# Diagonal blocks of the turned inverse: four ScalarE copies per chunk instead of a masked GpSimd product, from the third chunk on

## The chip, the cores and the metric

One Trainium2 chip. The program runs on 8 cores at once, each with its own part of the sequence and no exchange between them. The metric is the time on the device, in microseconds, of the slowest of the eight cores.

## The reference

One layer of a hybrid decoder: an input projection, an RG-LRU group and a gated-delta-net group beside it, an output projection and a SwiGLU feed-forward part, everything in float32. What matters here is the chunked gated delta rule, with 4 heads of 128:

```python
kkt = jnp.einsum("bhnid,bhnjd->bhnij", kb, k) * decay
A = jnp.eye(C) + jnp.where(strict, kkt, 0.0)
rhs = jnp.concatenate([v * beta[..., None], kb * jnp.exp(gc)[..., None]], axis=-1)
sol = triangular_solve(A, rhs, left_side=True, lower=True, unit_diagonal=True)
u, w = sol[..., :DV], sol[..., DV:]
...
def step(S, inp):
    qk_n, u_n, w_n, qd_n, kt_n, gl_n = inp
    v_new = u_n - jnp.einsum("bhcd,bhde->bhce", w_n, S)
    o = jnp.einsum("bhcd,bhde->bhce", qd_n, S) + jnp.einsum("bhij,bhje->bhie", qk_n, v_new)
    S = S * gl_n[..., None, None] + jnp.einsum("bhcd,bhce->bhde", kt_n, v_new)
    return S, o
```

The state S goes from chunk to chunk, so the chunks run one after another, and each needs the inverse of its unit triangular matrix A.

## The kernel before, in words

A core holds 1024 prompt tokens and 8 sample tokens. The work is staged: loading and splitting the input (0 to about 60 us of the span), the large projections (to about 200 us), the loop over chunks (about 207 to 298 us), the output projection, and the feed-forward part, which keeps TensorE busy from about 310 us to the end. Every engine runs a program written out in order, and semaphores tie the five programs together. There is no scheduler: an instruction behind a waiting one waits too.

The loop over chunks is `for t in range(1, NC)` with NC = 8 chunks of 128 tokens, in the programs of TensorE, VectorE, ScalarE and GpSimd. It carries the state through chunk t while it inverts the matrix of chunk t + 1:

- The 32 x 32 diagonal blocks of all matrices were inverted ahead of the loop. They lie packed in `d_all` (plain) and `d_turned` (transposed within each block); both are 128 partitions x chunk x head x 32. The second part of `d_turned`, chunks 3 to 8, is transposed by VectorE just ahead of the loop (L1691).
- `start_inverse(t)` on GpSimd spreads the blocks of `d_all` to the diagonal of `inverse(t)` (a part of `uu`) and zeros everywhere else, as a product with a mask of 0 and 1 (`block_diagonal`, L446).
- `turned_blocks(t)` does the same from `d_turned` to `d0`, a single buffer for all chunks. It waits for `mp_mm`, until TensorE has read `d0` for the chunk before.
- `block_rows(t)` on TensorE (L773) multiplies `inverse(t)` and `d0`. It waits for `d0_done` and for the second `take` of the chunk before. `keep_below(t)` on VectorE (L1583) masks the product to `mp`.
- `substitute(t, s)` on TensorE (L788), for s = 0, 1, 2, fills the blocks below the diagonal. After s = 0 VectorE subtracts (`first_rows`, L1589), after s = 1 and 2 ScalarE writes the rows (`take`, L1234).
- `key_state` (L800), `right_side` (L1603), `solve` (L812), `copy_z` (L1243), `state_change` (L823) and `update_state` (L1612) carry the state. `key_tail` and `scale_values` (both L1211) scale transposed keys and values.

Other work is laid into the loop: small projections (L742), query convolutions on VectorE (`convolve_queries`, L1637 and L1640, chunks t = 1 to 4), the last RG-LRU block (gates L701 and L1095, scan L1468, convolution L1405 and its first tap L1055 on ScalarE), and a little elimination of 8 x 8 matrices on GpSimd at t = 2 (L436, L439).

In one pass t of the loop TensorE runs `key_state(t)`, `substitute(t, 2)`, `turn_keys(t + 1)`, `block_rows(t + 1)`, `solve(t)`, `turn_values(t + 1)`, `substitute(t + 1, 0)`, small projections, `state_change(t)`, `substitute(t + 1, 1)`. ScalarE runs `take(t, 2)`, `key_tail(t + 1)`, `copy_z(t)`, `scale_values(t + 1)`, `take(t + 1, 1)`, and some of the other work between and behind these. VectorE runs `right_side(t)`, `keep_below(t + 1)`, the query convolution, `first_rows(t + 1)`, other work, `update_state(t)`. GpSimd runs `start_inverse(t + 1)` and then `turned_blocks(t + 2)`.

Of the kernel before, what the change touches and what calls it, by code (L numbers as in the profile page):

```python
# [16 lines left out]
ACT = mybir.ActivationFunctionType  # L17
# [10 lines left out]
NC = SEQ // P  # L28
# [20 lines left out]
BL = 32  # L49
NB = P // BL  # L50
# [78 lines left out]
def build(nc, i, o, scratch):  # L129
# [64 lines left out]
    d_all, d_turned = (E(n, [P, NC, H, BL]) for n in ("d_all", "d_turned"))  # L194

    plain = []
    for at, n in ((ring_at, 8), (ht_at, 8), (kv_at, 4), (kv_at + (4 * H * WC + 31) // 32 * 32, 4), (early_at, 4)):
# [5 lines left out]
    vp, rhs, z_, mp, d0, vp_s, rhs_s, z_s, st = (  # L203
        E(name, [P, H, P]) for name in ("vp", "rhs", "z_new", "mp", "d0", "vp_s", "rhs_s", "z_new_s", "st"))
# [49 lines left out]
    d_out, ts_in, d_turn = (S(n) for n in ("d_out", "ts_in", "d_turn"))  # L254
# [5 lines left out]
    k_tr, v_tr, mp_mm, x_mm, tmp_mm, z_mm, ds_mm = (  # L260
        S(n) for n in ("k_tr", "v_tr", "mp_mm", "x_mm", "tmp_mm", "z_mm", "ds_mm"))
    kt_done, vp_done, d0_done, tri_done, ti_done, x23_done, rhs_done, z_done, s_zero, s_done, ss_done, ss_in = (
        S(n) for n in ("kt_done", "vp_done", "d0_done", "tri_done", "ti_done", "x23_done", "rhs_done", "z_done",
                       "s_zero", "s_done", "ss_done", "ss_in"))
# [37 lines left out]
    D_PARTS = (slice(0, 2), slice(2, NC))  # L302
# [9 lines left out]
    def four(b, n=P, m=P):  # L312

        return psum[0:n, b, :].rearrange("p (h m) -> p h m", m=P)[:, :, 0:m]
# [42 lines left out]
    def rows(t):  # L357
        return P if t else LS
# [16 lines left out]
    def inverse(t):  # L375
        return uu[:, t - 1] if t else ts[:, :, :]
# [72 lines left out]
    with nc.Block() as block:  # L449
# [550 lines left out]
        def _(eng):  # L1000
# [97 lines left out]
            def gate_decay(j, *parts):  # L1098

                if 0 in parts:  # L1100
                    eng.wait_ge(rg_tanh, 6 * j + 6)
                    eng.activation(rb_t[:, :], rb_r[:, :], ACT.Tanh, scale=rg_calc[:, 2, j:j + 1],
                                   bias=rg_calc[:, 2, j:j + 1]).then_inc(rg_t, 1)
                    eng.wait_ge(rg_t, j + 1)
                    eng.activation(rb_r[:, :], rb_r[:, :], ACT.Exp, scale=rg_calc[:, 3, j:j + 1],
                                   bias=rg_calc[:, 3, j:j + 1])
                if 1 in parts:
                    eng.activation(rb_t[:, :], rb_t[:, :], ACT.Sqrt, scale=0.25).then_inc(rg_sq, 1)
# [106 lines left out]
            def key_tail(t):  # L1215
                eng.wait_ge(tables, 2)
                eng.wait_ge(k_tr, turned_at[t] + 1)
                if t > 2:
                    eng.wait_ge(ds_mm, H * (carried_at[t - 2] + 1))
                elif t == 0:  # L1220
                    eng.wait_ge(z_mm, H)
                scaled_rows(turned_keys(t), 2 if t else 6, rows(t), col(ft, t)).then_inc(kt_done, 1)

            def scale_values(t):
                eng.wait_ge(v_tr, turned_at[t] + 1)
                if t > 1:
                    eng.wait_ge(rhs_done, H * (solved_at[t - 1] + 1))
                scaled_rows(vp if t else vp_s, 2 if t else 6, rows(t), col(sv, t)).then_inc(vp_done, 1)

            def take(t, s):  # L1230

                n, first = (3 - s) * BL, (s + 1) * BL
                eng.wait_ge(x_mm, 3 * (t - 1) + s + 1)
                eng.activation(inverse(t)[0:n, :, first:], four(3, n)[:, :, first:], ACT.Copy,  # L1234
                               scale=-1.0).then_inc(x23_done, 1)

            def copy_z(t):
                n = rows(t)
                if t > 1:
                    eng.wait_ge(ds_mm, H * (carried_at[t - 1] + 1))  # L1240
                eng.wait_ge(z_mm, H * (solved_at[t] + 1))
                for half in range(2):
                    eng.activation((z_ if t else z_s)[0:n, 2 * half:2 * half + 2, :],  # L1243
                                   four(5 if t else 6, n)[:, 2 * half:2 * half + 2, :], ACT.Copy).then_inc(z_done, 1)
# [26 lines left out]
            def last_tanh(n, q):  # L1271
                gate_tanh(R - 1, n, (q,))

            for t in range(1, NC):
                take(t, 2)
                key_tail(t + 1)
                if t == 5:
                    gate_decay(3, 0)
                if t == 6:
                    gate_decay(3, 1)  # L1280
                if t in GATES_IN:
                    last_tanh(*GATES_IN[t][0])
                if t == 7:
                    square_queries(0)
                if t == 5:
                    key_tail(0)
                copy_z(t)
                scale_values(t + 1)
                if t == 5:
                    scale_values(0)  # L1290
                if t in GATES_IN:
                    last_tanh(*GATES_IN[t][1])
                for u in QUERIES[t]:
                    finish_query(TILES[u][1])
                take(t + 1, 1)
                if t == 1:
                    first_tap(11)
                if t in GATES_IN:
                    last_tanh(*GATES_IN[t][2])
                if t == 6:  # L1300
                    copy_z(0)
                if t in (2, 4):
                    finish_pair(4 if t == 2 else 5)
# [25 lines left out]
            for f in range(FT):  # L1329
                b = f % 2  # L1330
# [467 lines left out]
        def _(eng):  # L1798
# [83 lines left out]
            for n, cs in ((P, slice(0, NC)), (LS, slice(NC, MT))):  # L1882
                eng.tensor_tensor(ft[0:n, cs, :], kscale[0:n, cs, :], edec[0:n, 1, cs, :], ALU.mult)
                ins = eng.tensor_scalar(ne[0:n, cs, :], edec[0:n, 0, cs, :], -1.0, None, ALU.mult)
# [9 lines left out]
            def turned_blocks(t):  # L1894
                eng.wait_ge(d_turn, 1 if t - 1 < D_PARTS[0].stop else 2)
                eng.wait_ge(mp_mm, t - 1)
                block_diagonal(eng, d0[:, :, :], d_turned, t).then_inc(d0_done, 1)
# [16 lines left out]
            keep_state(11)  # L1914
            for t in range(1, NC):
                start_inverse(t + 1)
                if t + 2 <= NC:
                    turned_blocks(t + 2)
                if t in (1, 2):
                    query_rows(t - 1)  # L1920
                if t == 1:
                    finish_rg(2)
                if t == 2:
                    unit(xt8, LS, sol8)
                    eng.wait_ge(a8_in, 16)
                    eng.wait_ge(sol, SOL)
                    for j in range(LS - 1):
                        eliminate(eng, xt8, acomp8, xtmp, 0, j + 1, j, sol8, 2 + 2 * j)
                if t == 7:
                    finish_rg(3)  # L1930
                    eng.wait_ge(rg_fin, 4 * R)
                    eng.wait_ge(sm_out, R // 2)
                    eng.tensor_tensor(y_own[:, :, :], y_own[:, :, :], h_own[:, :, :], ALU.mult).then_inc(rgm_done, 1)
# [108 lines left out]
```

## Time and profile before

| | before |
|---|---|
| device time of the slowest core, median of 3 runs | 450.77 us (449.22, 450.77, 501.68) |
| the profiled execution's own time | 450.31 us |
| its span on the slowest core (core 3) | 448.5 us (444.6 to 448.5 over the cores) |
| TensorE busy | 419.2 us, 93% |
| VectorE busy | 235.7 us, 53% |
| ScalarE busy | 176.6 us, 39% |
| GpSimd busy | 78.0 us, 17% |

The run of 501.68 us is a disturbed one, so the profiled execution is held against the other two, whose mean is 450.0 us. The profiled time is 1.8 us longer than the span of its slowest core. In the timeline each row has the start, the duration from the first start to the last end of its instructions, and in brackets how long the engine was idle before it and what ended that. In the chain of work a row has the start, the time that the step holds the chain, and the engine and line. A granted clock of 1.00 is TensorE at 2.4 GHz, 0.50 at 1.2 GHz.

### The profile page before, as it was taken

Reading aid. Unit: us, or ns where it says so; the run is one execution under the profiler, and the core shown is the slowest. Engines: PE = TensorE matmul, PEld = TensorE weight load, DVE = VectorE, ACT = ScalarE, POOL = GpSimd, SP = SyncE. Lnnn points to the kernel's source line nnn. Section 1 sums busy time; section 2 is a strip of 40 time slices with the busy share of each in tenths; the row PEclk is TensorE's granted clock in tenths of the full one; section 3 lists DMA queues with packets and bytes.
Section 4 is the critical chain, followed back from the end, with each engine's and each line's share of the span. In section 5 each row is a group of like instructions: output and inputs, shape, how many; then the busy total and the mean of one; then the engine's idle time right before and its main releaser. Section 6 shows DMA issues by size and latency. Waiting matters only on the chain.

```text
span 448.5 us, 7927 instructions; the slowest of 8 cores (444.6 to 448.5 us)
## 1 busy us (share of the span) xinstructions
PE 419.2 (93%) x3160; PEld 397.7 (89%) x3160; DVE 235.7 (53%) x459; ACT 176.6 (39%) x396; POOL 78.0 (17%) x129
## 2 busy tenths in 40 slices
PE   0999999999999999999989979799999999999993
PEld 0998898879998999999878868789999999999993
DVE  1891597427895789997887545754211111110002
ACT  4961576478315812723544586323200000011110
POOL 1323029000110430014264232320000000000000
PEclk9999989999999999999999989899999999999998
DMA  7852010100120242238703960469989888800001
GB/s 201 264 195 95 0 50 0 48 31 18 51 68 6 67 143 94 94 82 250 258 0 130 289 200 1 189 233 316 312 326 285 274 299 292 248 1 0 1 1 50
DMA packets 29252, 61.23 MB, mean 137 GB/s; under 512 B 12448, under 2 KB 14752, under 8 KB 29216
## 3 DMA queue, kind: packets, MB, share of 16 engines
q1 hardware_dynamic: 29216, 60.73, 42.2%
q8 instruction: 25, 0.41, 0.4%
q14 instruction: 11, 0.09, 0.1%
HBM read 58.53 MB, written 2.19 MB: 135 GB/s over the span
## 4 chain that ended last, share of the span: by engine, by line
PE 83%; DVE 8%; ACT 3%; issue 3%; DMA 2%; POOLq 0%; POOL 0%; DVEq 0%; SPq 0%; ACTq 0%
PE psum L971 18%; PE psum L124 9%; PE psum L988 9%; PE psum L125 9%; PE psum L126 9%; PE psum L742 4%; PE psum L701 3%; PE psum L879 3%; PE psum L800 2%; PE psum L788 2%; PE psum L748 2%; DMA xs<-in_x_t 2%; PE psum L674 2%; PE psum L773 2%; PE psum L686 1%
## 5 line engine op out<-in xcount | busy, mean ns | idle before, releaser
L124 PE MATMUL psum<-ht,w_hi 128*128 128x344 f32 x288 | 101.8, 354 | 11.4 <-DVE w_lo L1357 11.4
L125 PE MATMUL psum<-ht,w_hi 128*128 128x344 f32 x288 | 93.4, 324 | 0.0
L126 PE MATMUL psum<-ht,w_lo 128*128 128x344 f32 x288 | 93.4, 324 | 0.0
L971 PE MATMUL psum<-hfs,plain 128*128 128x136 f32 x704 | 81.9, 279 | 0.0
L971 PEld LDWEIGHTS psum<-hfs,plain 128*128 128x128 f32 x704 | 81.7, 190 | 0.0
L124 PEld LDWEIGHTS psum<-ht,w_hi 128*128 128x128 f32 x288 | 55.5, 193 | 14.9 <-issue 13.3
L125 PEld LDWEIGHTS psum<-ht,w_hi 128*128 128x128 f32 x288 | 55.5, 193 | 3.1 <-issue 1.9
L126 PEld LDWEIGHTS psum<-ht,w_lo 128*128 128x128 f32 x288 | 55.4, 192 | 0.0
L1778 DVE TENSOR_TENSOR gu<-psum,rs_own 128x272 f32<-128x272 f32 x22 | 9.7, 441 | 63.4 <-PE psum L971 63.4
L988 PE MATMUL psum<-hh,plain 128*128 128x136 f32 x352 | 42.1, 279 | 0.0
L988 PEld LDWEIGHTS psum<-hh,plain 128*128 128x128 f32 x352 | 41.4, 190 | 0.0
L1334 ACT ACTIVATE sg<-gu 128x136 f32<-128x136 f32 x22 | 7.0, 317 | 71.8 <-DVE gu L1778 71.8
L1754 DVE TENSOR_TENSOR xo<-xo,psum 128x136 f32<-128x136 f32 x16 | 4.7, 295 | 47.1 <-PE psum L988 39.2
L742 PE MATMUL psum<-xq,plain 128*128 128x140 f32 x192 | 24.4, 284 | 0.0
L742 PEld LDWEIGHTS psum<-xq,plain 128*128 128x128 f32 x192 | 23.4, 190 | 0.0
L1405 DVE SCALAR_TENSOR_TENSOR rb_xc<-raw,conv_w,rb_xc 128x1035 f32<-128x1035 f32 x12 | 17.4, 1450 | 5.3 <-ACT rb_xc L1055 5.2
L1405 DVE SCALAR_TENSOR_TENSOR kk<-raw,conv_w,kk 128x1035 f32<-128x1035 f32 x12 | 15.6, 1297 | 7.4 <-ACT kk L1058 7.2
L1830 POOL COPY states<-raw 128x3 f32<-128x3 f32 x12 | 4.3, 359 | 84.8 <-DVE raw L1396 84.8
L446 POOL TENSOR_TENSOR uu<-cst,d_all 128x512 f32<-128x512 f32 x8 | 10.3, 1292 | 45.4 <-PE psum L773 45.4
L788 PEld LDWEIGHTS psum<-uu,mp 128*96 128x96 f32 (+2 forms) x192 | 13.5, 141 | 5.0 <-issue 1.9
L788 PE MATMUL psum<-uu,mp 128*96 128x96 f32 (+2 forms) x192 | 16.0, 228 | 1.9 <-DVE uu L1589 1.5
L701 PE MATMUL psum<-rb_xc,rg_w 128*128 128x346 f32 (+1 forms) x48 | 17.0, 457 | 0.0
(244 smaller groups left out, 684.6 us busy)
## 6 DMA issues: line engine op xcount, KB each, us to landing
plain<-in_w SPq DMA_DIRECT2D x86, 512.0 KB, 5.8
w_raw<-in_w SPq DMA_DIRECT2D x10, 512.0 KB, 3.7
xs<-in_x_t SPq DMA_DIRECT2D x8, 516.0 KB, 7.2
w_raw<-in_w SPq DMA_DIRECT2D x2, 384.0 KB, 8.7
xo<-in_x_t SPq DMA_DIRECT2D x1, 544.0 KB, 8.4
out_y<-hf SPq DMA_DIRECT2D x2, 272.0 KB, 2.7
rg_w<-in_rg_w SPq DMA_DIRECT2D x1, 512.0 KB, 5.8
scratch_a<-uu SPq DMA_DIRECT2D x32, 16.0 KB
```

The source lines that it names most:

```text
L124: pe.matmul(out, w_hi, x_hi, start=start, stop=False)
L125: pe.matmul(out, w_hi, x_lo, start=False, stop=False)
L126: return pe.matmul(out, w_lo, x_hi, start=False, stop=stop)
L446: return eng.tensor_tensor(by_block(out), by_block(over(diag, P)), compact[:, t - 1, :, :].unsqueeze(2).to_broadcast([P, H, NB, BL]), ALU. ...
L701: eng.matmul(psum[:, gate_bank(j, n, q), 0:m], rg_w[:, j, q, :], rb_xc[:, a:a + m], start=True, stop=True).then_inc(gate_mm, 1)
L742: mm = eng.matmul(small_bank(u), plain[home(u)][:, f, :], xq[:, f, :], start=f == 0, stop=f == KT - 1)
L788: mm = eng.matmul(psum[0:n, 3, h * P + first:(h + 1) * P], mp[:, h, 0:n], inverse(t)[:, h, first:], start=True, stop=True)
L879: mm = eng.matmul(bank(b, P, NO), plain[home(u)][:, f, :], mixs[f], start=f == 0, stop=f == KT - 1)
L971: mm = eng.matmul(bank(2 * (f % 2) + q, P, NO), plain[home(u)][:, d, :], hfs[:, d, :], start=d == 0, stop=d == KT - 1)
L988: mm = eng.matmul(bank(4 + d % 2, P, NO), plain[home(u)][:, n % KT, :], hh[:, f, :], start=f == 0, stop=f == FT - 1)
L1405: eng.scalar_tensor_tensor(out=dst, in0=raw[u % 2][:, q:q + WC], scalar=taps(u, q), in1=dst, op0=ALU.mult, op1=ALU.add).then_inc(conv, 1)
L1778: eng.tensor_tensor(gu[b][:, :, :], psum[:, 2 * b:2 * b + 2, 0:NO], rs_own[:, :].unsqueeze(1).to_broadcast([P, 2, NO]), ALU.mult).then_inc ...
```

## The change

The filling of `d0` for chunks 3 to 8 goes from GpSimd to ScalarE. ScalarE gets a function that waits for the same two semaphores and then copies the four 32 x 32 blocks (for 4 heads at once, 32 partitions x 128 elements a piece) from `d_turned` to the diagonal of `d0`; the zeros off the diagonal, which the products for chunks 1 and 2 have written, stay. It is called behind `take(t + 1, 1)` at t = 1 to 6. Chunks 1 and 2 keep the masked product, on VectorE and GpSimd.

```diff
@@ ScalarE program
+            def turned_blocks(t):
+
+                eng.wait_ge(d_turn, 1 if t - 1 < D_PARTS[0].stop else 2)
+                eng.wait_ge(mp_mm, t - 1)
+                for b in range(NB):
+                    at = slice(b * BL, (b + 1) * BL)
+                    ins = eng.activation(d0[at, :, at], d_turned[at, t - 1, :, :], ACT.Copy)
+                ins.then_inc(d0_done, 1)
+
...
                 take(t + 1, 1)
+                if t + 2 <= NC:
+                    turned_blocks(t + 2)
                 if t == 1:
                     first_tap(11)
@@ GpSimd program
             for t in range(1, NC):
                 start_inverse(t + 1)
-                if t + 2 <= NC:
-                    turned_blocks(t + 2)
                 if t in (1, 2):
                     query_rows(t - 1)
```

On ScalarE, from the end of pass t = 1 into pass t = 2, the difference of the two programs reads as follows. The 64x4x64 row is `take(2, 1)`, L1055 the first tap of the last RG-LRU convolution, the 32x4x32 row `take(2, 2)`, and `d_162` is `d0`.

```order
 L1200 ACTIVATE qq<-qq 128x139
 L1234 ACTIVATE uu<-psum 64x4x64
+L1243 ACTIVATE d_162<-d_turned 32x4x32 x4
 L1055 ACTIVATE rb_xc<-raw_112,rg_par,conv_w 128x1035
 L1234 ACTIVATE uu<-psum 32x4x32
 L1211 ACTIVATE kt_157<-psum,ft 128x128 x4
```

Four copies now stand between the two `take` of chunk 2, ahead of the first tap.

On ScalarE, at the end of pass t = 4 and the start of pass t = 5 (a tanh of the gates L1095, a silu of `z_own` L1206, `take(5, 2)`, `key_tail(6)`), before:

```order
L1200 ACTIVATE qq<-qq 128x139
L1234 ACTIVATE uu<-psum 64x4x64
L1095 ACTIVATE rb_i<-psum,rg_calc 128x343
L1206 ACTIVATE z_own<-z_own 128x272
L1234 ACTIVATE uu<-psum 32x4x32
L1211 ACTIVATE kt_156<-psum,ft 128x128 x4
```

and in the changed program:

```order
L1200 ACTIVATE qq<-qq 128x139
L1234 ACTIVATE uu<-psum 64x4x64
L1243 ACTIVATE d_162<-d_turned 32x4x32 x4
L1095 ACTIVATE rb_i<-psum,rg_calc 128x343
L1206 ACTIVATE z_own<-z_own 128x272
L1234 ACTIVATE uu<-psum 32x4x32
L1211 ACTIVATE kt_156<-psum,ft 128x128 x4
```

The copies stand ahead of two other instructions here, all of them ahead of `take(5, 2)`.

On GpSimd, in passes t = 1 and 2 (`start_inverse` writes `uu`, L1907 and L1908 are small copies of query rows), before:

```order
L446 TENSOR_TENSOR uu<-cst,d_all 128x512
L446 TENSOR_TENSOR d_162<-cst,d_turned 128x512
L1907 COPY states<-qx 128x2x3
L1908 COPY states<-qx 128x2x3
L1848 COPY st_h<-rb_i 128x1
L1849 COPY st_h<-rb_i 128x1
L1850 COPY h_own<-rb_i 128x128
L1851 COPY h_own<-rb_i 128x8
L446 TENSOR_TENSOR uu<-cst,d_all 128x512
L446 TENSOR_TENSOR d_162<-cst,d_turned 128x512
```

and in the changed program, where lines behind ScalarE's new function have numbers higher by 11:

```order
L446 TENSOR_TENSOR uu<-cst,d_all 128x512
L1918 COPY states<-qx 128x2x3
L1919 COPY states<-qx 128x2x3
L1859 COPY st_h<-rb_i 128x1
L1860 COPY st_h<-rb_i 128x1
L1861 COPY h_own<-rb_i 128x128
L1862 COPY h_own<-rb_i 128x8
L446 TENSOR_TENSOR uu<-cst,d_all 128x512
```

One product of two per pass is gone, and what stood behind it follows `start_inverse` directly. The programs of TensorE, VectorE and the DMA queue are the same as before.

## Rows read from the trace of the kernel before

**Rows 1.** Chain of work that ended last, passes t = 1 and t = 2.

```profile
219.34 1.27 DVE qq L1640
...
220.64 0.37 DVE qq L1640
...
225.10 1.26 PE psum L800 x8
...
229.79 1.28 DVE qq L1640
...
235.16 1.26 PE psum L800 x8
```

**Rows 2.** Instructions of line L446 by form: durations in ns, minimum, median, maximum.

```profile
L446 POOL TENSOR_TENSOR d<-cst,d_turned x7: 1269/1283/2267, 209.6 to 272.8; 128x512 f32<-128x512 f32 x7
```

**Rows 3.** Timeline of GpSimd, t = 1 and t = 2.

```profile
219.18 1.27 POOL L446 TENSOR_TENSOR d<-cst,d_turned 128x512 f32<-128x512 f32 x1
...
229.61 1.28 POOL L446 TENSOR_TENSOR d<-cst,d_turned 128x512 f32<-128x512 f32 x1
```

**Rows 4.** Timeline of TensorE, `substitute(2, 1)` and `substitute(3, 1)`.

```profile
223.01 0.68 PE L788 MATMUL psum<-uu,mp 128*64 128x64 f32 x8
...
233.45 0.68 PE L788 MATMUL psum<-uu,mp 128*64 128x64 f32 x8
```

**Rows 5.** Timeline of ScalarE, `take(2, 1)` to `take(2, 2)`.

```profile
223.73 0.38 ACT L1234 ACTIVATE uu<-psum 64x256 f32<-64x256 f32 x1 [1.59 <-PE psum L788]
...
224.93 1.25 ACT L1055 ACTIVATE rb_xc<-raw,rg_par,conv_w 128x1035 f32<-128x1035 f32 x1 [0.82 <-DVE rb_i L1468]
...
226.77 0.27 ACT L1234 ACTIVATE uu<-psum 32x128 f32<-32x128 f32 x1 [0.59 <-PE psum L788]
```

**Rows 6.** Timeline of ScalarE, three instructions in a row at t = 3.

```profile
237.48 0.43 ACT L1206 ACTIVATE z_own<-z_own 128x272 f32<-128x272 f32 x1 [2.93 <-DVE z_own L1628]
...
237.81 0.25 ACT L1234 ACTIVATE uu<-psum 32x128 f32<-32x128 f32 x1
...
237.97 1.09 ACT L1211 ACTIVATE kt<-psum,ft 128x128 f32<-128x128 f32 x4
```

**Rows 7.** Instructions of line L1211, `key_tail`, durations in ns.

```profile
L1211 ACT ACTIVATE kt<-psum,ft x32: 342/368/379, 206.4 to 280.2; 128x128 f32<-128x128 f32 x32
```

**Rows 8.** Busy time by stretch, core 3 (sum over PE, PEld, DVE, ACT, POOL), t = 3 and 4.

```profile
240.00:250.00 10.00, 10.00 (x87) 8.81 (x86) 5.89 (x14) 5.22 (x16) 2.28 (x3) 1.00 0.73 238
250.00:260.00 10.00, 10.00 (x89) 8.96 (x88) 6.26 (x16) 5.49 (x18) 2.31 (x3) 1.00 1.00 302
```

**Rows 9.** Timeline of VectorE, `update_state(3)`.

```profile
245.37 1.12 DVE L1612 SCALAR_TENSOR_TENSOR st<-st,edec,psum 128x128 f32<-128x128 f32 x4 [2.04 <-PE psum L823]
```

**Rows 10.** Timeline of ScalarE, `take(4, 2)`, then `take(5, 2)` and `key_tail(6)`.

```profile
248.03 0.27 ACT L1234 ACTIVATE uu<-psum 32x128 f32<-32x128 f32 x1 [0.64 <-PE psum L788]
...
258.26 0.27 ACT L1234 ACTIVATE uu<-psum 32x128 f32<-32x128 f32 x1 [0.33 <-PE psum L788]
...
258.90 1.14 ACT L1211 ACTIVATE kt<-psum,ft 128x128 f32<-128x128 f32 x4 [0.37 <-PE psum L748]
```

**Rows 11.** Timeline of TensorE, core 3, t = 5, to `key_state(6)`.

```profile
264.88 1.01 PE L748 MATMUL psum<-cst,vv 128*8 128x128 f32 x4 [2.66 <-ACT uu L1211]
...
268.44 1.16 PE L800 MATMUL psum<-st,kk 128*128 128x128 f32 x8
```

**Rows 12.** Timeline of ScalarE, `take(6, 2)` and `copy_z(0)`.

```profile
270.00 0.27 ACT L1234 ACTIVATE uu<-psum 32x128 f32<-32x128 f32 x1 [1.08 <-PE psum L788]
...
277.32 0.64 ACT L1243 ACTIVATE z_new_s<-psum 8x256 f32<-8x256 f32 x2 [0.59 <-PE psum L812]
```

**Rows 13.** Timeline of TensorE, core 6, the instructions of rows 11.

```profile
264.00 0.60 PE L748 MATMUL psum<-cst,vv 128*8 128x128 f32 x4 [2.66 <-ACT uu L1211]
...
266.03 1.17 PE L800 MATMUL psum<-st,kk 128*128 128x128 f32 x8
```

**Rows 14.** Busy time of one stretch, core 3; the value behind POOL's is the clock.

```profile
265.00:266.00 1.00, 1.00 (x6) 0.78 (x5) 0.00 (x0) 1.00 (x6) 0.00 (x0) 0.50 0.09 33
```

## The prediction

> **What bounds the kernel now.** I read the page first, for the shares: TensorE is busy for 93% of the span, so a microsecond counts only where TensorE waits. I then read the chain of work that ended last from 205 to 300 us, where the change acts, to see who holds each pass of the chunk loop, and the timeline of each engine for the same stretch, to see how much room lies beside it. The loop has three regimes:
>
> - Passes t = 1 and 2 (217 to 238 us) hang on VectorE. The chain goes from `block_rows` through `keep_below`, the query convolution (L1637, then three L1640), `first_rows` and some RG-LRU work to `update_state`, and back to TensorE at `key_state` (L800). Of the three L1640, which have the same shape, the first holds the chain for 1.27 and 1.28 us, and one of the others for 0.37 us [rows 1]. The first one begins 0.16 and 0.18 us after GpSimd began its product to `d0`, which takes 1.27 and 1.28 us there [rows 3]: it ends 0.16 and 0.18 us after that product does (219.34 + 1.27 against 219.18 + 1.27). So VectorE stands still while GpSimd's `d0` product runs, 0.90 us in each pass.
> - Passes 3 and 4 (238 to 259 us) are TensorE's own: it is busy for all of both stretches [rows 8], and VectorE waits 2.04 us for TensorE before `update_state(3)` [rows 9]. The same stall of L1640 is there, and costs nothing.
> - Pass 5 hangs on ScalarE, from `key_tail(6)` at 258.90 us [rows 10] through tanh, a table load, an exp and a scaling, until TensorE goes on at 264.88 us after 2.66 us of idling [rows 11]. Passes 6 and 7 hang on TensorE and then on VectorE's scan, and GpSimd's `d0` product is not beside that scan.
>
> Behind the loop TensorE works nearly without a gap, and never waits for weights, so what the loop gains or loses moves the end by as much.
>
> **What is removed.** Six GpSimd products of 1.28 us ([rows 2]; the seventh, for chunk 2, stays). As work of GpSimd they are worth nothing: `start_inverse`, which TensorE does need, stands ahead of them, and there is much idle time behind. Their worth is the stall above. At t = 1 and 2 it is on the chain: 2 x 0.90 = 1.80 us at most. I take 0.80 each. GpSimd's two small copies of query rows now follow `start_inverse` directly and read SBUF as well, so they may hold the first L1640 for part of their 0.3 us; 0.60 each is the low bound. At t = 3 and 4 the gain is hidden behind TensorE. At t = 5 it was the other way round (the `d0` product of 2.27 us is the one that waited [rows 2]), and at t = 6 VectorE works from PSUM beside it: nothing.
>
> The Trainium skill, "SBUF — State Buffer", section "SBUF: two separate sides", has a rule for this: VectorE, in an instruction with two SBUF inputs or in a two-port mode, and a GpSimd instruction that reads SBUF exclude each other for a whole instruction, and ScalarE has a port of its own. By that rule the trace agrees, with 1.27 us against 0.37 us, and the copies on ScalarE would hold nobody up.
>
> What limits the gain is the next to be late. TensorE's `substitute(2, 1)` ends at 223.69 us, 1.41 us ahead of `key_state(2)` at 225.10, and `substitute(3, 1)` at 234.13, 1.03 us ahead of 235.16 [rows 1, 4]. Both leave room for 0.8 us (the second one moves with the first pass's gain).
>
> **What is added.** Four ScalarE copies of 32 x 128 elements per pass, SBUF to SBUF. The trace has no such instruction, so I bound it. The nearest below is `take(t, 2)`: same output shape, from PSUM, 0.25 us long, and the next instruction begins 0.16 us after it [rows 6]; four would hold the engine for 0.64 us. Above stands the scaling L1211, 128 elements wide: four of them span 1.14 us at 0.37 us each, so one every 0.26 us [rows 7, 10], four 1.03 us. From SBUF there is the silu of 272 elements, with the next start 0.33 us later [rows 6]; the difference to `take` is 0.17 us for 144 elements, which leaves about 0.18 us for 128. I take 4 x 0.19 = 0.75 us, nearer to the low end, because a plain copy has no scale operand to fetch, as `take` has none. Neither semaphore that the function waits for can be late: both are passed a microsecond or more before.
>
> What 0.75 us of ScalarE costs in each pass, where instructions in a row overlap by 0.10 us (237.48 + 0.43 against 237.81 [rows 6]), so that each idle time holds 0.10 us more than it shows:
>
> - t = 1: between the two `take` of chunk 2 ScalarE idles for 0.82 + 0.59 us around the first tap [rows 5], with the overlap 1.51. If all else comes 0.80 us earlier, 0.71 us are left. Cost 0.75 - 0.71 = 0.04.
> - t = 2: 2.93 us of idling [rows 6]. Cost 0.
> - t = 3: the pieces push the tanh of the gates and then `take(4, 2)`, for which `block_rows(5)` waits on a TensorE that is otherwise never idle. The room is 0.64 + 0.10 = 0.74 us [rows 10]. Cost 0.01.
> - t = 4: the room ahead of `take(5, 2)` is 0.43 us [rows 10]. `block_rows(6)` comes 0.32 us late, but all of that lies ahead of the 2.66 us for which TensorE waits for ScalarE [rows 11]. `key_tail(6)`, where ScalarE's own stretch begins, has 0.37 us more, 0.90 with the overlaps. Cost 0.
> - t = 5: room 1.18 us, and t = 6: 0.69 us ahead of `copy_z(0)` [rows 12], with more behind it. Cost 0.
>
> **The sum.** -0.80 - 0.80 + 0.04 + 0.01 = -1.55 us against the profiled execution's 450.31 us: 448.8 us. That execution lies 0.3 us above the mean of the two undisturbed runs (450.0) and 0.5 us below the median that is shown, so the median of undisturbed runs after should be 448.5 to 448.8. With pieces of 1.03 us in all the costs are 0.32 (t = 1), 0.29 (t = 3) and 0.13 (t = 4), and the sum is -0.86: 449.4. With 0.64 us and the full 1.80 us it is 448.5, and with gains of 0.60 each and 0.75 us of pieces 449.1.
>
> **The rivals.**
>
> *ScalarE becomes the bound; slower.* The pieces' starts may not overlap at all: 4 x 0.368 = 1.47 us [rows 7]. Then t = 1 loses 0.76 of its 0.80, t = 3 costs 0.73, t = 4 0.57 and t = 5 0.29: 0.75 us slower in sum, 451.1 us. It decides from about 1.28 us per four pieces (0.32 each), where the losses are as large as the 1.60 us. Against it: no row of ScalarE shows instructions that don't overlap. Chance 0.10.
>
> The Trainium skill, "ScalarE: Activation LUTs", section "Rules for kernel authors", speaks for this rival: it budgets some 0.3 us per ACTIVATE (with a pointer as bias) and 0.83 ns per element. By that rule four pieces are 1.62 us, an estimate, and the time would be about 451.7 us. The trace has `take` at 0.25 us for 128 elements, below that, without the pointer.
>
> *The stall moves and does not go.* Something else holds L1640 for as long, for instance `start_inverse` in GpSimd's hands a bit longer with the copies behind it, or the gain is waited away at TensorE. Then the pieces alone remain, which the room holds: 450.3 us. For it speaks only that L1637 in front is itself stretched, by `start_inverse`, which stays. Chance 0.13.
>
> *TensorE's clock falls once less, or once more.* After the 2.66 us of idling the granted clock of core 3 is 0.50 (1.2 GHz) [rows 14], and from there to `key_state(6)` it takes 3.56 us [rows 11]. Core 6 idles as long, keeps 1.00, and takes 2.03 us [rows 13]. Such a fall costs 1.53 us, and which core has one differs. One less on the slowest core: 448.8 - 1.5 = 447.3, chance 0.12 (the change takes idle time from TensorE). One more: 450.3, chance 0.08.
>
> **How the numbers follow.** The forecast itself, with its own range of 448.0 to 449.6, has 0.57, the rivals 0.10, 0.13, 0.12 and 0.08. The range reaches down to the lost fall of the clock and up past the two cases at 450.3, and leaves out the slower rival: 447.0 to 450.8 us. None of the cases comes near 2% (9 us), which is about what a measurement of this kernel can tell from no change: within 2% 0.97, faster 0.02, slower 0.01.
>
> **What would show it.** In the changed profile L1640 should show no duration near 1.27 us at t = 1 and 2, and three of them should span about 1.15 us, not 2.06. The four copies should hold ScalarE for 0.64 to 1.03 us. From L773 of t = 1 to L773 of t = 3 the loop should be 1.5 us shorter, and unchanged from there to the end, but for a fall of the clock. GpSimd should be busy for 6 x 1.28 = 7.7 us less. The forecast is wrong if the first L1640 stays long, or if TensorE idles ahead of `block_rows(5)` by more than 0.3 us.

## The result, and the profile after

| | before | after |
|---|---|---|
| median of 20 runs, us | 450.70 | 449.31 |
| ratio of the two, with its 95% interval | | 0.9972 [0.9961, 0.9983] |
| profiled execution, its own time, us | 450.31 | 449.37 |
| span of the slowest core, us | 448.5 (core 3) | 447.6 (core 1) |
| mean of the eight cores' spans in the profiled execution, us | 446.4 | 445.1 |
| GpSimd busy, us | 78.0 | 69.5 |
| ScalarE busy, us | 176.6 | 182.6 |

The change gains 0.28%, some 1.3 us. In some runs the cores of one die, or of both, show a lower clock and the time is 470 us or more; ratios and mean spans, here and below, leave these runs out, and medians do not, so that the one median of 472.29 us below says nothing. The time is near the forecast, 448.8 us, but the next views show that it is not made up of the forecast's terms.

The first view is the chain of work that ended last, core 1 of the kernel after, passes t = 1 and 2 (columns as in [rows 1]; L1651 is the old L1640, and L800 is `key_state`).

```profile
218.81 0.37 DVE qq L1651
...
219.21 0.37 DVE qq L1651
...
223.47 0.29 ACT d L1243
...
223.77 0.31 ACT d L1243
...
224.09 0.31 ACT d L1243
...
224.41 0.30 ACT d L1243
...
224.74 1.19 ACT rb_xc L1055
...
228.90 0.38 DVE qq L1651
...
233.38 1.26 PE psum L800 x8
```

The first query product holds the chain for 0.37 us where it held it for 1.27 [rows 1]: the stall of 0.90 us is gone in both passes, in full. GpSimd's two small copies, for which I had deducted 0.10 us, take nothing from it. GpSimd is busy for 8.5 us less, where the forecast had 6 x 1.28 = 7.7; the product at t = 5 had taken 2.25 us (the one of 2.27 us in [rows 2], which the forecast took for it, is that for chunk 2, which stays). But the four copies are now on the chain of pass 1. The timeline of ScalarE of the same core shows what they hold:

```profile
223.19 0.38 ACT L1234 ACTIVATE uu<-psum 64x256 f32<-64x256 f32 x1 [1.60 <-PE psum L788]
...
223.47 1.25 ACT L1243 ACTIVATE d<-d_turned 32x128 f32<-32x128 f32 x4
...
224.74 1.25 ACT L1055 ACTIVATE rb_xc<-raw,rg_par,conv_w 128x1035 f32<-128x1035 f32 x1
...
245.08 1.25 ACT L1243 ACTIVATE d<-d_turned 32x128 f32<-32x128 f32 x4
...
246.35 0.55 ACT L1095 ACTIVATE rb_r<-psum,rg_calc 128x346 f32<-128x346 f32 x1
```

From the first copy to the next other instruction it is 1.27 us, and the copies start 0.32 us apart. The forecast took 0.75 us, with 1.03 us as its upper bound. The consequences are at `block_rows` (L773) on TensorE. This is the timeline of core 4 of the kernel after, where the clock never fell in the loop:

```profile
214.73 1.10 PE L773 MATMUL psum<-d,uu 128*128 128x96 f32 x8
...
224.82 1.10 PE L773 MATMUL psum<-d,uu 128*128 128x96 f32 x8 [0.41 <-ACT uu L1234]
...
234.94 1.10 PE L773 MATMUL psum<-d,uu 128*128 128x96 f32 x8 [0.82 <-ACT uu L1234]
...
245.71 1.10 PE L773 MATMUL psum<-d,uu 128*128 128x96 f32 x8 [0.39 <-ACT uu L1234]
...
256.77 1.10 PE L773 MATMUL psum<-d,uu 128*128 128x96 f32 x8 [0.70 <-ACT uu L1234]
...
266.72 1.10 PE L773 MATMUL psum<-d,uu 128*128 128x96 f32 x8
...
275.39 1.10 PE L773 MATMUL psum<-d,uu 128*128 128x96 f32 x8
```

and this the same of core 6 of the kernel before, which had no fall of the clock in the loop either:

```profile
215.87 1.10 PE L773 MATMUL psum<-d,uu 128*128 128x96 f32 x8
...
226.32 1.10 PE L773 MATMUL psum<-d,uu 128*128 128x96 f32 x8
...
237.33 1.10 PE L773 MATMUL psum<-d,uu 128*128 128x96 f32 x8 [0.82 <-ACT uu L1234]
...
247.57 1.10 PE L773 MATMUL psum<-d,uu 128*128 128x96 f32 x8
...
257.80 1.10 PE L773 MATMUL psum<-d,uu 128*128 128x96 f32 x8
...
268.02 1.10 PE L773 MATMUL psum<-d,uu 128*128 128x96 f32 x8
...
276.79 1.10 PE L773 MATMUL psum<-d,uu 128*128 128x96 f32 x8
```

The differences of neighbouring starts are the lengths of the passes, and they are the ruler for all that follows. On cores without a fall of the clock they repeat within some 0.03 us, in every kernel. "Loop" is from the first `block_rows`, 9.50 us ahead of that of pass 1 on most cores, to the last.

| pass | before | after | difference |
|---|---|---|---|
| 1 | 10.45 | 10.09 | -0.36 |
| 2 | 11.01 | 10.12 | -0.89 |
| 3 | 10.24 | 10.77 | +0.53 |
| 4 | 10.23 | 11.06 | +0.83 |
| 5 | 10.22 | 9.95 | -0.27 |
| 6 | 8.77 | 8.67 | -0.10 |
| loop | 70.42 | 70.16 | -0.26 |

TensorE used to be busy without a break in passes 3 and 4 [rows 8]. Now it waits 0.39 and 0.70 us for `take`, and the loop gives back all but 0.26 us of the 1.8 us that VectorE gained. So about 1 us of the measured gain has another origin.

The list of cores of the kernel after (the first column is the span, the second the mean granted clock) points to it:

```profile
core 1: 447.6 us, clock 0.985
core 2: 442.7 us, clock 0.992
core 3: 446.0 us, clock 0.988
core 4: 443.1 us, clock 0.992
```

and so do two stretches of the busy times by stretch, core 4 of the kernel after and then core 3 of the kernel before (the value behind POOL's is the granted clock):

```profile
260.00:270.00 10.00, 7.75 (x71) 6.56 (x70) 4.80 (x15) 9.76 (x28) 1.28 (x1) 1.00 0.05 18
285.00:290.00 5.00, 5.00 (x45) 4.51 (x45) 2.69 (x13) 1.78 (x11) 0.03 (x1) 1.00 0.39 122
```

```profile
260.00:270.00 10.00, 7.34 (x59) 6.50 (x58) 4.18 (x8) 7.61 (x19) 3.37 (x2) 0.83 0.48 152
285.00:290.00 5.00, 2.73 (x31) 2.55 (x32) 2.96 (x8) 0.64 (x2) 2.18 (x6) 0.87 1.00 396
```

TensorE's clock falls to 1.2 GHz for 3 to 4 us behind an idle stretch on some cores, and does not on others. There are three such places: around 225 us, behind the wait for `key_state(2)`; at 260 to 270 us, in pass 5; and at 285 to 295 us, behind pass 7. In the kernel before, a fall makes passes 1 and 2 together 0.9 us longer, pass 5 11.74 us long instead of 10.22, and the stretch from the last `block_rows` to the output projection 19.29 us instead of 17.65 (18.2 to 18.3 where it comes late). In the kernel after, a fall makes pass 5 11.24 us long instead of 9.95. In the profiled execution of before, 2, 5 and 8 of the eight cores had a fall at the three places; after, 0, 5 and 3. By those prices that is 2.4 us per core before and 1.5 us after. The slowest core, which sets the time, has two falls in both executions: core 3 before and core 1 after, both in pass 5 and behind pass 7. Its 0.9 us come from a loop that is 0.38 us shorter and from a start of the loop 0.56 us earlier. This was a reading of one execution of each, and the experiments had to test it.

### The profile page after: what moved, and what is told of

The parts are those of the page before. It is cut to its first block, busy times and chain, and to the rows that moved or that the text cites. A ratio compares the mean times of both kernels' runs of the same rounds, so it can differ in the third digit from the quotient of the medians.

```text
span 447.6 us, 7945 instructions; the slowest of 8 cores (442.7 to 447.6 us)
## 1 busy us (share of the span) xinstructions
PE 419.2 (94%) x3160; PEld 397.2 (89%) x3160; DVE 232.5 (52%) x459; ACT 182.6 (41%) x420; POOL 69.5 (16%) x123
## 4 chain that ended last, share of the span: by engine, by line
PE 82%; DVE 7%; ACT 4%; issue 3%; DMA 2%; POOLq 0%; POOL 0%; DVEq 0%; SPq 0%; ACTq 0%
PE psum L971 18%; PE psum L988 9%; PE psum L124 9%; PE psum L126 9%; PE psum L125 9%; PE psum L742 4%; PE psum L701 3%; PE psum L879 3%; PE psum L788 2%; PE psum L800 2%; PE psum L773 2%; PE psum L674 2%; PE psum L748 2%; DMA xs<-in_x_t 2%; PE psum L686 1%
## 5 line engine op out<-in xcount | busy, mean ns | idle before, releaser
L446 POOL TENSOR_TENSOR uu<-cst,d_all 128x512 f32<-128x512 f32 x8 | 10.4, 1296 | 53.0 <-PE psum L773 53.0
L1354 ACT ACTIVATE sqd<-xo 128x136 f32<-128x136 f32 x8 | 2.5, 316 | 36.1 <-DVE xo L1765 36.1
```

Source lines behind the costliest of these rows:

```text
L446: return eng.tensor_tensor(by_block(out), by_block(over(diag, P)), compact[:, t - 1, :, :].unsqueeze(2).to_broadcast([P, H, NB, BL]), ALU. ...
```

## The experiments

For each kernel I give the median, the ratio to the kernel before in runs of the same call, and three readings of the profiled execution: the clean loop (a core without a fall), the cores with a fall at the three places, and the mean span of the eight cores over its runs. By the last one the kernel before has 446.3 us (26 runs, mean clock 0.987) and the kernel after 445.4 us (18 runs of another call, 0.988).

| kernel | median | ratio [95%] | clean loop | falls | mean span |
|---|---|---|---|---|---|
| before | 450.70 | | 70.42 | 2, 5, 8 | 446.3 |
| after | 449.31 | 0.9972 [0.9961, 0.9983] | 70.16 | 0, 5, 3 | 445.4 |
| copies early | 448.33 | 0.9961 [0.9941, 0.9982] | 69.49 | 0, 4, 5 | 444.6 |
| copies for chunks 3, 4 | 448.15 | 0.9952 [0.9938, 0.9966] | 69.17 | 0, 6, 7 | 444.6 |
| before + idle copies | 449.71 | 0.9977 [0.9963, 0.9991] | 71.38 | 2, 2, 3 | 445.9 |
| neither | 447.91 | 0.9938 [0.9922, 0.9954] | 68.62 | 0, 4, 4 | 443.7 |
| before, filled | 449.18 | 0.9959 [0.9939, 0.9980] | 70.43 | 0, 0, 0 | 444.4 |
| before, filled at all places | 446.94 | 0.9938 [0.9917, 0.9959] | 70.43 | 0, 0, 0 | 444.1 |
| after, filled | 448.67 | 0.9955 [0.9937, 0.9973] | 70.15 | 0, 0, 0 | 443.8 |
| early, chunks 3, 4 | 472.29 | 0.9968 [0.9931, 1.0005] | 68.62 | 0, 1, 7 | 444.0 |
| the same, filled | 446.38 | 0.9914 [0.9896, 0.9932] | 68.62 | 0, 0, 1 | 442.5 |

### The two effects in the loop, apart

*GpSimd's product and ScalarE's copies together.* The kernel before, with the copies added on ScalarE, into a buffer that nobody reads:

```diff
+            def idle_copies(t):
+                eng.wait_ge(d_turn, 2)
+                for b in range(NB):
+                    at = slice(b * BL, (b + 1) * BL)
+                    eng.activation(dead[at, :, at], d_turned[at, t - 1, :, :], ACT.Copy)
...
                 take(t + 1, 1)
+                if t + 2 <= NC:
+                    idle_copies(t + 2)
```

> The kernel before, with the four copies on ScalarE added where the change has them, written to a buffer that nobody reads: GpSimd still fills d0. It has the cost of the change without its gain. Theory A: passes 1 and 2 as before (10.45 and 11.03 us, since ScalarE has 1.5 us of room there while VectorE is held), passes 3 and 4 as in the changed kernel (10.77 and 11.07), 0.3 us back in pass 5: 1.1 us slower than before, about 451.4 us. If the copies cost nothing, as the forecast had it for 0.75 us in all, 450.3 us.

*Neither.* The changed kernel without the call of the copies, TensorE waiting for `d0_done` of the first two only. The filling of `d0` for chunks 3 to 8 is left out.

```diff
                 take(t + 1, 1)
-                if t + 2 <= NC:
-                    turned_blocks(t + 2)
...
-                eng.wait_ge(d0_done, t)
+                eng.wait_ge(d0_done, min(t, 2))
```

> The changed kernel without the copies: d0 is filled for chunks 1 and 2 alone, and chunks 3 to 8 are computed with the blocks of chunk 2 (that part of the computation is left out). It has the gain without the cost. Theory A: passes 9.55, 10.1, 10.24, 10.23 us, 1.8 us faster than before, about 448.5 us, the same as with the early copies. If the stall of L1640 had another holder than the product to d0, the passes 1 and 2 stay at 10.45 and 11.03 us.

The clean loops of the four corners: product alone 70.42, copies alone 70.16, both 71.38, neither 68.62 us. Without copies the products cost 1.80 us, which is 2 x 0.90 (pass 1 9.55, pass 2 10.12, all others as before). Without products the copies cost 1.54 us; beside them 0.96, since ScalarE has more room in pass 1 while VectorE is held. The loop of theory A stands in every pass that it named. (In the kernel with neither, chunks 3 to 8 get the blocks of chunk 2; it was 0.6 us faster than forecast.)

The time of the kernel with both does not fit, and this miss was the most useful: 1.1 us slower was expected, and it is 0.23% faster than before, though its loop is 0.96 us longer. Its mean clock over 10 runs is 0.990 against 0.987, and in the profiled execution it has 7 falls on eight cores against 15. The clock is the only thing found in it that is better. Its mean span is 0.4 us shorter.

*The product as the holder.* The changed kernel, with the product back on GpSimd at t = 1 and 2, into a dead buffer:

```diff
                 start_inverse(t + 1)
+                if t <= 2:
+                    eng.wait_ge(d_turn, 2)
+                    if t == 2:
+                        eng.wait_ge(dead_done, 1)
+                    block_diagonal(eng, dead[:, :, :], d_turned, t + 2).then_inc(dead_done, 1)
```

> The changed kernel, with GpSimd's masked product back behind start_inverse at t = 1 and t = 2, but written to a buffer that nobody reads; ScalarE still fills d0. If the product itself holds VectorE, whatever waits for it: the three L1640 (here L1651) take 2.06 us at t = 1 and 2 again, not 1.16, passes 1 and 2 go back to 10.45 and 11.03 us, and the loop is 1.3 us longer than the changed kernel's. If the stall came from the hand-over of d0 (its semaphore or its buffer), they stay at 1.16 us and 10.09 and 10.13 us.

The timelines of VectorE and then of GpSimd, core 7 of this kernel (L1653 is the old L1640, L448 the old L446), at t = 1:

```profile
218.97 2.06 DVE L1653 SCALAR_TENSOR_TENSOR qq<-qx,conv_w,qq 128x139 f32<-128x139 f32 x3
```

```profile
218.81 1.26 POOL L448 TENSOR_TENSOR dead<-cst,d_turned 128x512 f32<-128x512 f32 x1
```

2.06 us again, in both passes, and passes of 10.45 and 11.03 us. Nobody waits for that product. Its running alone holds VectorE. This kernel has one run, of 450.21 us, a clean loop of 71.43 us, and falls on 2, 2 and 5 cores: with the wait for `key_state(2)` back at 1.41 us, the falls around 225 us are back too.

### Where the copies stand

*Earlier in the pass.*

```diff
                 if t == 5:
                     scale_values(0)
+                if t + 2 <= NC:
+                    turned_blocks(t + 2)
                 if t in GATES_IN:
                     last_tanh(*GATES_IN[t][1])
...
                 take(t + 1, 1)
-                if t + 2 <= NC:
-                    turned_blocks(t + 2)
```

> The changed kernel, with the four ScalarE copies called earlier in each pass: behind scale_values(t + 1) and ahead of the second tanh of the gates and of take(t + 1, 1), where ScalarE idled for 1.3 to 1.9 us before the change. Theory A (two effects in the loop: GpSimd's product held VectorE for 0.90 us at t = 1 and t = 2, and the four copies hold ScalarE for 1.27 us where the engine has less room than that): the copies now cost nothing at t = 1, 3 and 4. From block_rows (L773) of t = 1 to that of t = 2 9.55 us, t = 2 to 3 10.1, t = 3 to 4 10.24, t = 4 to 5 10.23, all without a fall of the clock; 1.8 us faster than before, about 448.5 us. Theory B (the copies take what they take wherever they stand, because ScalarE's own program is the bound of passes 3 and 4): passes 3 and 4 stay at 10.77 and 11.07 us, and the time stays that of the changed kernel, 449.3 us.

Passes 1 to 4 take 9.55, 10.14, 10.24 and 10.23 us, as theory A had it; theory B falls. But pass 5 takes 11.07 us without a fall, 0.85 more than I expected. The timeline of ScalarE, core 3 of this kernel:

```profile
265.69 1.25 ACT L1243 ACTIVATE d<-d_turned 32x128 f32<-32x128 f32 x4
...
266.96 0.38 ACT L1234 ACTIVATE uu<-psum 64x256 f32<-64x256 f32 x1
```

`take(6, 1)` waits for the copies. I had read 1.29 us of room there from core 3, whose clock was down; on core 6 of the kernel before, at full clock, ScalarE does not idle ahead of it (the first row), and ahead of `take(6, 2)` it idles for 0.96 us:

```profile
266.29 0.36 ACT L1234 ACTIVATE uu<-psum 64x256 f32<-64x256 f32 x1
...
267.60 0.27 ACT L1234 ACTIVATE uu<-psum 32x128 f32<-32x128 f32 x1 [0.96 <-PE psum L788]
```

*ScalarE for chunks 3 and 4 only.*

```diff
                 take(t + 1, 1)
-                if t + 2 <= NC:
+                if t <= 2:
                     turned_blocks(t + 2)
...
                 start_inverse(t + 1)
+                if 3 <= t and t + 2 <= NC:
+                    turned_blocks(t + 2)
```

> ScalarE copies only for chunks 3 and 4 (called at t = 1 and 2, where the change has them), the masked product on GpSimd for chunks 5 to 8 as before. Theory A: passes 10.09, 10.13, 10.24, 10.23 us: the gain of passes 1 and 2 (0.36 and 0.90 us) without the loss of passes 3 and 4; 1.2 us faster than before, about 449.1 us. Theory C (the time after follows from how often TensorE's clock falls, and the loop's own length matters little): the same number of falls as the changed kernel, and its time, 449.3 us.

Passes 10.09, 10.12, 10.24, 10.23 and 10.22 us: the gain of passes 1 and 2 without the loss behind. The median, 448.15 us, is 1 us below theory A's. Its mean clock, 0.988, is that of the kernel after, with 13 falls in the one profiled execution, and its mean span is 0.7 us below that of the kernel after and 1.7 us below that of before. Theory C, that only the falls matter, falls with it.

*Both at once*: chunks 3 and 4 only, copied behind `scale_values`.

> ScalarE copies for chunks 3 and 4 alone, called behind scale_values(t + 1) at t = 1 and 2 as in the run with early copies, the product on GpSimd for chunks 5 to 8. Theory A: passes 9.55, 10.13, 10.24, 10.23 and, without a fall, 10.22 us, so the loop is as short as without any copies or products (68.6 us), 1.8 us less than before: 448.0 to 448.5 us.

The clean loop is 68.62 us, that of the kernel that fills nothing at all. End to end it is unclear: the interval of its ratio reaches past 1. Its mean span, 444.0 us, is 2.3 below that of before.

### The clock

TensorE's idle time filled with matmuls of a constant, in the kernel before, after, and the best one:

```diff
+            def keep_busy(n):
+                eng.wait_ge(sm_scaled, 5)
+                for _ in range(n):
+                    eng.matmul(psum[:, 0, 0:P], ident, ident, start=True, stop=True)
...
                 if t == 5:
+                    keep_busy(7)
                     turn_values(0)
...
                 state_change(t)
+                if t == 7:
+                    keep_busy(5)
...
                 if t == 7:
+                    keep_busy(3)
                     key_query(0)
```

> The kernel before, with idle time of TensorE filled: 7 matmuls of a constant (128 x 128, into a PSUM bank that nobody uses then) ahead of turn_values(0) at t = 5, where it idled for 2.66 us, 5 behind state_change(7), where it idled for 1.53, and 3 ahead of key_query(0), 0.95. Theory A (a good part of the difference between the kernels is the number of falls of TensorE's clock behind idle stretches): no core falls to 1.2 GHz around 260 to 270 or 285 to 290 us, pass 5 takes 10.22 us on every core, the stretch behind the last block_rows 17.65 us, and the time is 448.0 us, 2.3 us less than before. Theory D (the falls follow from something else than the idling, or come later instead): as many falls as before, 450.3 us.

> The changed kernel with the same filling. Theory A: its loop is then shorter than the filled kernel before by the loop's own difference only, 0.26 us (passes 10.09, 10.13, 10.77, 11.07 and 9.95 us against 10.45, 11.02, 10.24, 10.23 and 10.22), and the time is 447.7 us. If the gain of the change is all in the loop's own length, the two filled kernels differ by 1.3 us, as the plain ones do.

Busy times by stretch, core 3 of the kernel before, filled:

```profile
260.00:270.00 10.00, 8.93 (x86) 8.21 (x83) 5.17 (x11) 8.64 (x23) 3.51 (x2) 1.00 0.54 198
285.00:290.00 5.00, 4.92 (x56) 4.62 (x57) 3.16 (x15) 0.64 (x2) 1.68 (x4) 1.00 0.83 302
```

Where core 3 had 0.83 and 0.87, there is 1.00, and so on all eight cores of both profiles: pass 5 is 10.22 us on each core of the kernel before and 9.94 on each of the kernel after, and the stretch behind the loop is 17.63 to 17.67 us in both. Where the idling is filled, 13 falls of before and 8 of after are gone. The falls follow from the idling; theory D falls. The work that TensorE does in addition costs nothing measurable, because it had waited there. The ratios of the two filled kernels, 0.9959 and 0.9955, are 0.2 us apart, where the plain ones are 1.3 us apart; with intervals of 0.9 us to either side that alone settles nothing. The mean spans are sharper: 444.4 and 443.8 filled, 446.3 and 445.4 plain.

In the kernel before, the place around 225 us was not filled, though this one execution shows no fall there. So (the two further arguments are the PSUM bank and the value of the semaphore that is waited for):

```diff
                 if t > 1:
+                    if t in (2, 3):
+                        keep_busy(4 if t == 2 else 3, 1, 4)
                     key_state(t)
```

> The kernel before with TensorE's idle time filled as in the first filled run, and also ahead of key_state(2) (4 matmuls, where it idled for 1.41 us) and of key_state(3) (3, 1.03 us). In the kernel before, two of the eight cores had a fall of the clock at 225 us, which the filling so far left alone. Theory A: that was the rest of the difference in clock between the filled kernels (0.9918 before, 0.9933 after, mean over the cores): the loop is 70.4 us on every core of every profile, the mean clock 0.993, and the mean span over the cores 444.1 us, 0.27 us over that of the filled changed kernel (443.8). If the rest had another origin, the mean span stays at 444.4.

Its mean span is 444.09 us (9 runs, standard error 0.08), 0.29 us above the filled kernel after (443.80, 7 runs, standard error 0.10), and the loops differ by 0.28. The agreement is closer than the evidence: the two were run in different calls, and against the kernel before of its own call (446.6 and 446.4 us) each is 2.5 to 2.6 us shorter, with no difference between them that stands out from an uncertainty of some 0.2 us. On the metric, the slowest core, the ratios are 0.9938 and 0.9955, the other way round, and their intervals overlap. So with the clock kept up in both, these runs leave the change a gain of a few tenths of a microsecond, as its loop has it, or none, and not the 1.3 us of the plain kernels. The kernel before with 22 matmuls that compute nothing needed, and otherwise unchanged, is faster (0.9938) than the change makes it (0.9972).

> The same, with TensorE's idle time filled as in the two others. Theory A: loop 68.6 us and no falls on any core, 1.8 us less than the filled kernel before: 446.2 us, 4 us less than the kernel before. Theory D: as without the filling, 448.2 us.

446.38 us, 0.86% below before, the fastest of all.

### What a copy costs

Four copies each in another form per pass, in the kernel before, at the place of the change:

```diff
+                    if t == 1:
+                        eng.activation(dead[at, :, at], d_turned[at, 2, :, :], ACT.Copy)
+                    if t == 2:
+                        eng.activation(dead[:, :, at], d_turned[:, 2, :, :], ACT.Copy)
+                    if t == 3:
+                        eng.activation(dead[0:BL, :, at], d_turned[0:BL, 2, :, :], ACT.Copy)
+                    if t == 4:
+                        eng.activation(dead[at, b, :], d_turned[at, 2, :, :].rearrange("p h i -> p (h i)"), ACT.Copy)
+                    if t == 5:
+                        eng.activation(dead[at, :, at], psum[at, 0, 0:P].rearrange("p (h i) -> p h i", i=BL), ACT.Copy)
```

> The kernel before, with four copies on ScalarE at the place where the change has them, to a buffer that nobody reads, in another form in each pass, to price one copy of 128 elements: t = 1 the change's own form (SBUF, four groups of 32 partitions, output in strides of 128), t = 2 all 128 partitions each time, t = 3 the same 32 partitions each time, t = 4 four groups, output contiguous, t = 5 four groups with the input in PSUM. In the changed kernel four took 1.25 us, one starting 0.32 us after the other. Theory P (the source costs it: SBUF against PSUM): t = 1 to 4 alike, 1.25 us, and t = 5 near take's spacing of 0.16 us, 0.75 us for four. Theory Q (going from one group of partitions to another costs it): t = 2 and 3 near 0.75 us, t = 5 1.25 us. Theory R (the strided output): t = 4 alone is short.

The timeline of ScalarE, core 7 of this kernel (in this order t = 1 to 5):

```profile
223.66 1.25 ACT L1244 ACTIVATE dead<-d_turned 32x128 f32<-32x128 f32 x4
...
234.11 0.89 ACT L1246 ACTIVATE dead<-d_turned 128x128 f32<-128x128 f32 x4
...
246.53 0.89 ACT L1248 ACTIVATE dead<-d_turned 32x128 f32<-32x128 f32 x4
...
256.79 1.25 ACT L1250 ACTIVATE dead<-d_turned 32x128 f32<-32x128 f32 x4
...
268.81 1.09 ACT L1252 ACTIVATE dead<-psum 32x128 f32<-32x128 f32 x4
```

Theory Q holds, with a limit. One copy lasts 0.30 us whichever SBUF form it has (0.292 to 0.310 us). Four on the same partitions, 32 or all 128, span 0.89 us, so one starts every 0.20 us, over the tail of the one before. Four on four different groups of 32 span 1.25 us, one every 0.32 us: no overlap is left. Strided or contiguous output makes no difference, and the source in PSUM only shortens each (0.27 us). The forecast's 0.18 us per piece was about right for copies that stay on their partitions. The change's don't.

The instruction behind the four narrows it down. It is a tanh on all 128 partitions, at t = 3 behind copies that all start at partition 0, and at t = 4 behind a last copy on partitions 96 to 127:

```profile
247.32 0.52 ACT L1096 ACTIVATE rb_r<-psum,rg_calc 128x346 f32<-128x346 f32 x1
...
258.05 0.55 ACT L1096 ACTIVATE rb_i<-psum,rg_calc 128x343 f32<-128x343 f32 x1
```

At t = 3 it starts 0.10 us ahead of the last copy's end (246.53 + 0.89 = 247.42), and at t = 4 only as the last copy ends (256.79 + 1.25 = 258.04), though its partitions take in those of the copy. So shared partitions are not enough: in these rows an instruction overlaps the one before where both start at the same partition. This kernel has one run, of 450.28 us.

## Why the prediction was near, and which step failed

- *VectorE's stall at t = 1 and 2*: right, in mechanism and place. The gain is 0.90 us each, the top of the stated bounds, where I took 0.80. The rule of the Trainium skill, "SBUF — State Buffer", section "SBUF: two separate sides", that VectorE with two SBUF inputs and a GpSimd instruction that reads SBUF exclude each other for a whole instruction: the trace agrees, and the kernel with the product to a dead buffer shows it (the first query product takes 1.27 us beside a product of 1.26 us).
- *The price of the copies*: the step that failed. "I take 4 x 0.19 = 0.75 us", bounds 0.64 to 1.03; measured 1.27. All rows I had priced it from showed one instruction followed by another that starts at the same partition (0), and "instructions in a row overlap by 0.10 us" was taken as a property of the engine. The estimate by the Trainium skill, "ScalarE: Activation LUTs", section "Rules for kernel authors", was 0.41 us per piece and 1.62 us for four; the measurement, 0.32 and 1.27, lies below it and above my bound.
- *The room in each pass*: the method was right and the sizes follow from the price. With 1.27 us in place of 0.75, the forecast's own rooms give costs of 0.56 (t = 1), 0.53 (t = 3) and 0.37 (t = 4), and 0.09 at t = 5; measured are 0.54, 0.53 and 0.56 for passes 4 and 5 together. At t = 1 the agreement is partly luck: with the gain of 0.90 us that came, the same working has 0.61 us of room and a cost of 0.66. At t = 5 the room of 1.18 us was read from core 3, behind a fall of the clock. Core 6 of the kernel before, at full clock, idles for 0.96 us ahead of `take(6, 2)`, with the overlap 1.06. That makes the cost 0.21 at t = 5 and 0.58 for both passes. The forecast set 0.3 us of idling ahead of `block_rows(5)` as its limit, and it is 0.39.
- *The sum*: -1.55 us was forecast for the loop, and it is -0.26. "It decides from about 1.28 us per four pieces", said the slower rival, and the pieces take 1.27: the loop is just on the gaining side.
- *TensorE's clock*: given 0.12 as a rival for one fall less on the slowest core, at 1.5 us. As stated it did not happen: the slowest core of each profiled execution has two falls. The direction was right over all cores, and it was wrong to set it beside the forecast instead of in it. The mean span is 1.0 us shorter, of which the loop explains 0.26; the remaining 0.7 us, uncertain by some 0.2, is put down to the clock, which is higher over the runs (0.987 to 0.988).
- *The range and the verdict* (within 2%) held. That the point was near is luck: a loop overrated by 1.3 us and a gain that the sum did not hold made up for each other.

What stays open: how the change saves most of its falls. It takes idle time from TensorE ahead of `key_state(2)` (1.41 us [rows 1, 4] to 0.52). Over all profiled executions 7 of 40 cores with 1.41 us there had a fall, and none of 56 with 0.52, so this part is well borne out; but on 2 of 8 cores at 0.9 us it is worth only some 0.2 us in the mean. The fall in pass 5 has no such simple order: behind the same 2.66 us of idling it came on 5, 6, 4 and 1 of eight cores in the kernels before, with chunks 3 and 4 only, with neither, and with the early copies for chunks 3 and 4. And behind pass 7, where the idling is the same in all, it came on 8 cores before, 3 after, and 4 with neither. One profiled execution each is too little to say more.

## What to carry to other kernels

Price a small instruction by rows in which its neighbours have the same relation to each other, not only the same size: four pieces on four groups of partitions cost ScalarE 1.6 times as much as four on the same ones. When work leaves an engine because it holds another, move only the part of it that is on the chain (here chunks 3 and 4), and to a place where the new engine is idle at full clock. Where TensorE waits a microsecond or two in a kernel that it bounds, look at the granted clock of every core behind the wait: filling the idle time with matmuls that nobody needs was worth more here than the change.

## What the runs showed of the hardware that I had not expected

- ScalarE overlapped the end of one copy with the start of the next where both start at the same partition, and not where they go from one group of 32 to another: one every 0.20 us against 0.32 us, for 128 elements from SBUF.
- Falls of TensorE's clock to 1.2 GHz behind idle stretches as short as 1.41 us (2 of 8 cores), or 1.53 and 0.95 us, 0.7 us apart (8 of 8 cores in one execution, 3 of 8 in another), in a kernel that is otherwise 93% busy. With the idle time filled, 1 core of 32 had one, in the four filled profiles.
- Adding copies on ScalarE that nobody reads made the kernel 0.23% faster (0.9977 [0.9963, 0.9991]), though its loop grew by 0.96 us; its mean clock was 0.990 against 0.987.
